# A conditioned two-layer decoder on eight cores: one condition vector instead of three as TensorE rows in the scan, sixteen row blocks as early VectorE columns

## The edit

Vectors 3 and 4 are no longer row blocks. The scan has one row block ahead and one in each round, for vector 2 alone, in the three places of `cring`. Their sixteen blocks go in front of the column blocks (the host lays them out transposed). Early columns grow from 30 to 44, with two of them loaded into `scan_cols` without a wait, and late ones from 58 to 60. The bias of columns 24 to 39 is added in an operation of its own after the w_out stage.

```diff
-PE_COLS = 40
-FIRST_COLS = 40
-EARLY_COLS = 30
+PE_COLS = 24
+FIRST_COLS = 24
+EARLY_COLS = 44
...
-LATE_VECTORS = (2, 3, 4)
+LATE_VECTORS = (2,)
 ROWS_N = KC * len(LATE_VECTORS)
-ROWS_AHEAD, ROWS_ROUND = 3, 3
+ROWS_AHEAD, ROWS_ROUND = 1, 1
...
-GLU_COLS, OUT_COLS, QUERY_COLS = (2, 1, 1, 1, 1, 1, 1, 1), (1, 1, 1, 1, 1, 1, 1, 1), (1, 1, 1, 1, 1, 1, 1, 0)
+GLU_COLS, OUT_COLS, QUERY_COLS = (2, 1, 2, 1, 2, 1, 2, 1), (1, 2, 1, 2, 1, 2, 1, 1), (2, 2, 2, 2, 2, 2, 2, 1)
 BEFORE_GLU, BEFORE_QUERY = 4, 2
...
-PHASE_COLS = (0, 3, 4, 4, 3)
+PHASE_COLS = (0, 3, 4, 5, 4)
...
-        ROW_PLACES = [5, 6] + [(0, 1, 2, 3, 4, 7, 8)[k % 7] for k in range(ROWS_N - 2)]
-        EARLY_PLACES = [9, 10, 11, 12, 13, 14, 15, 16, 1, 2, 3, 4, 0, 17, 18, 19, 20, 12, 13, 14, 15, 16, 17, 18, 19, 20, 12, 13, 14, 15]
+        ROW_PLACES = [k % OWN_COLS for k in range(ROWS_N)]
+        EARLY_PLACES = [3, 4] + list(range(9, 21)) + ([3, 4] + list(range(12, 21))) * 3
+        EARLY_PLACES = EARLY_PLACES[:EARLY_COLS]
...
-            rows(2, 3, 4, 5, 6)
+            rows(0, 1, 2)
...
-            rows(0, 1)
             for n in range(AT["w_in"] + SLOTS, AT["w_glu"] + SLOTS):
                 load_block(n)
-            rows(*range(7, ROWS_N))
+            rows(*range(3, ROWS_N))
...
-            sp.wait_ge(s_cdone, CRING_USED)
+            sp.wait_ge(s_rpe, ROWS_N)
             load_columns(OWN_COLS)
...
             dve.wait_ge(s_cvec, 2 + len(LATE_VECTORS))
-            do(v.tensor_tensor(cond[:, 16:40], bank[2][:, 0:24], bcond[:, 16:40], ALU.add))
+            do(v.tensor_tensor(cond[:, 16:PE_COLS], bank[2][:, 0:PE_COLS - 16], bcond[:, 16:PE_COLS], ALU.add))
             for m in range(8):
                 residual("w_out", 2, m)
                 early_columns(OUT_COLS[m])
+            dve.wait_ge(s_cdone, 40 - PE_COLS)
+            do(v.tensor_tensor(cond[:, PE_COLS:40], cond[:, PE_COLS:40], bcond[:, PE_COLS:40], ALU.add))
             scales(FFN0)
```

More of the change, by code:

```diff
@@ L442, in build @@
                        [("early", _n) for _n in range(EARLY_COLS) if EARLY_PLACES[_n] == _k] for _k in range(len(PLACES))]
[L443 to L447, removed]
+        s_rowin = s_cond[:OWN_COLS]
         s_early = {_k: signal for _k, signal in zip(
-            sorted(set(EARLY_PLACES), reverse=True), s_got + [sem(f"s_early{_k}") for _k in range(4)])}
+            sorted(set(EARLY_PLACES), reverse=True), s_got + [sem(f"s_early{_k}") for _k in range(1)])}
         early_got = [sum(1 for _k in EARLY_PLACES if s_early[_k] is signal) for signal in s_got]
@@ L464, in in_place @@
             if kind == "row":
-                return s_rowin[k], 16 * (2 if s_rowin[k] is s_turn_places else use + 1)
+                return s_rowin[k], 16 * (use + 1)
             return s_early[k], 16 * (use - row_users(k) + 1)
@@ L1988, in lay_out @@
         "time_d": np.ascontiguousarray(np.broadcast_to(np.arange(STEPS_N, dtype=f), (P, STEPS_N))),
-        "w_cond0": np.ascontiguousarray(w_cond.reshape(KC, P, 16, D)[:, :, 0:5].transpose(2, 0, 1, 3)).reshape(40, P, D),
+        "w_cond0": np.ascontiguousarray(w_cond.reshape(KC, P, 16, D)[:, :, 0:3].transpose(2, 0, 1, 3)).reshape(24, P, D),
         "w_cond": np.ascontiguousarray(cond_rows[FIRST_COLS:]),
```

## What the kernel has to compute

```python
cond = (silu(c) @ w_cond + b_cond).reshape(B, 16, 1024)      # w_cond: 1024 x 16384, 64 MB
# layer 0
h = modulate(rmsnorm(x, norm_mix[0]), cond[0], cond[1])
y = s5_mixer(h, ...)     # w_in, state space scan, gelu, gate with w_glu, w_out
x = x + cond[2] * y
h = modulate(rmsnorm(x, norm_ffn[0]), cond[3], cond[4])
x = x + cond[5] * peer(h, w_q0, sub_keys0, u0, v0)   # 8 heads x top 16 of 16384 experts per token
# shared keys and values (cond[12], cond[13]); layer 1: window attention, then peer
# with cond[6..11]; at the end the final norm with cond[14], cond[15]
```

## The kernel as it stood

| | before |
|---|---|
| median of 3 runs | 1047.71 us (1042.96 to 1047.98) |
| profiled execution, its own time | 1041.95 us |
| its span on the slowest core (core 5) | 1040.1 us |
| spans of the cores 0 to 3 | 960.8 to 993.4 us |
| spans of the cores 4 to 7 | 1029.4 to 1040.1 us |
| PE, DVE, POOL, ACT busy | 55%, 58%, 47%, 13% |
| DMA | 304.93 MB, mean 293 GB/s |
| chain that ended last | DMA 39%, PE 25%, issue 17%, DVE 10%, POOL 6% |

### One profiled run, no edit

How to read it: one execution, slowest core, us unless ns; L and a number is a source line. 1 busy time by engine, 2 the same in 40 slices (tenths; PEclk the granted TensorE clock), 3 DMA queues, 4 the chain that set the end, 5 groups by cost and what they waited for, 6 DMA issues and landing times.

```text
span 1040.1 us, 10791 instructions; the slowest of 8 cores (960.8 to 1040.1 us)
## 1 busy us (share of the span) xinstructions
PE 573.6 (55%) x3904; PEld 274.8 (26%) x3904; DVE 605.0 (58%) x1349; ACT 138.3 (13%) x255; POOL 494.0 (47%) x431
## 2 busy tenths in 40 slices
PE   4795769878104950487039700576345766700496
PEld 1584547866101210212022200111111113400112
DVE  7867525573878248743759246933990037598901
ACT  6456001122101000100011000000000011110000
POOL 3100002110687668676867646757786100058870
PEclk9998867989556985698559955798579985655698
DMA  8974746998999999999999999999989966889994
GB/s 277 313 235 124 214 138 220 294 336 265 328 338 328 331 331 332 338 326 334 337 339 325 331 332 331 322 334 323 315 266 331 335 202 231 275 299 338 310 295 152
DMA packets 85013, 304.93 MB, mean 293 GB/s; under 512 B 10592, under 2 KB 11232, under 8 KB 84576
## 3 DMA queue, kind: packets, MB, share of 16 engines
q0 software_dynamic: 59616, 216.03, 63.1%
q1 hardware_dynamic: 24624, 87.50, 25.2%
q10 hardware_dynamic: 720, 0.71, 0.2%
HBM read 305.12 MB, written 0.13 MB: 293 GB/s over the span
## 4 chain that ended last, share of the span: by engine, by line
DMA 39%; PE 25%; issue 17%; DVE 10%; POOL 6%; ACT 2%; SPq 0%; POOLq 0%; DVEq 0%; ACTq 0%
DMA big<-v_tab,big 18%; DMA big<-u_tab,big 17%; POOL big L669 6%; PE upper L1740 6%; PE lower L1515 4%; DMA big<-w_cond 3%; PE lower L1608 3%; PE inner L1620 2%; PE lower L1569 2%; PE upper L1653 1%; PE upper L1648 1%; DMA ring<-w_glu 1%; DVE big L1279 1%; DMA ring<-w_out 1%; DVE pT_before L1279 1%
## 5 line engine op out<-in xcount | busy, mean ns | idle before, releaser
L1740 PE MATMUL upper<-big 128*32 128x512 f32 x768 | 286.7, 641 | 323.5 <-DVE big L1289 278.7
L669 POOL DMA_INDIRECT big<-u_tab,big x192 | 231.2, 1204 | 244.2 <-DVE big L1259 144.0
L669 POOL DMA_INDIRECT big<-v_tab,big x192 | 233.5, 1216 | 81.0 <-issue 44.9
L1740 PEld LDWEIGHTS upper<-big 128*32 128x32 f32 x768 | 67.0, 114 | 533.7 <-DVE big L1289 280.6
L1279 DVE SCALAR_TENSOR_TENSOR big<-big 128x1024 bf16<-128x1024 f32 x96 | 117.6, 1225 | 141.0 <-DMA big<-u_tab,big 139.8
L1279 DVE SCALAR_TENSOR_TENSOR pT_before<-big 128x1024 bf16<-128x1024 f32 x96 | 117.4, 1223 | 36.1 <-DMA big<-u_tab,big 34.9
L476 POOL DMA_DIRECT2D big<-w_cond x25 | 13.4, 536 | 165.3 <-PE inner L1620 116.0
L1515 PE MATMUL lower<-big,ring 128*128 128x160 f32 x384 | 60.4, 316 | 10.4 <-ACT big L714 4.8
L1297 DVE COPY big<-upper 128x512 f32<-128x512 f32 x2 | 1.4, 691 | 104.8 <-PE upper L1740 104.8
L1515 PEld LDWEIGHTS lower<-big,ring 128*128 128x128 f32 x384 | 56.7, 201 | 14.7 <-issue 5.3
L866 ACT COPY big<-upper 128x512 f32<-128x512 f32 x10 | 5.5, 588 | 248.6 <-PE upper L1740 248.6
(11 more groups left out here) (305 smaller groups left out, 750.9 us busy)
## 6 DMA issues: line engine op xcount, KB each, us to landing
cring<-w_cond SPq DMA_DIRECT2D x32, 512.0 KB, 8.3
cond_late<-w_cond SPq DMA_DIRECT2D x28, 512.0 KB, 9.2
big<-w_cond POOLq DMA_DIRECT2D x25, 512.0 KB, 9.7
big<-w_cond SPq DMA_DIRECT2D x24, 512.0 KB, 8.5
ring<-w_in SPq DMA_DIRECT2D x8, 512.0 KB, 9.9
ring<-w_glu SPq DMA_DIRECT2D x8, 512.0 KB, 5.3
ring<-w_out SPq DMA_DIRECT2D x8, 512.0 KB, 7.9
ring<-peer_wq SPq DMA_DIRECT2D x8, 512.0 KB, 8.9
```

The lines of the kernel that those rows point to most:

```text
L669: nc.gpsimd.indirect_dma_start(gathered[:, n % GATHERS], None, (U_TAB if table == "u" else V_TAB)[g // SEEN], bass.IndirectOffsetOnAxis(id ...
L1740: done = mm(bank[SUM_BANKS[half]][part, :], spread[:, g % 2, s], gathered[:, k, half * 512:half * 512 + 512], start=s < QUAD, stop=s >= EX ...
```

## Timing with the edit

Run time went up by 0.6%.

| | before | after |
|---|---|---|
| median us (20 runs each, lowest to highest) | 1052.22 (1041.68 to 1061.55) | 1054.60 (1049.96 to 1060.04) |
| ratio after / before, 95% interval | | 1.006 (1.0032 to 1.0087) |
| profiled span, slowest core | 1040.1 us | 1049.3 us |
| profiled spans of cores 4 to 7, mean | 1036.5 us | 1041.7 us |
| end of the scan, mean of cores 4 to 7 | 165.0 us | 150.8 us |

The kernel got about 0.6% slower, some 6 us. The ratio leaves out executions in which four of the cores ran slow at a lower clock, so it isn't the quotient of the medians. The end of the scan, taken where VectorE's last operation in it starts, in one profiled execution, did come 14.2 us earlier; 90 us later the lead had turned into a lag of 5.4 us, and that lag is what stands at the end.

The account below looks back on a forecast made before the run. It took TensorE to bound the scan and DMA the product stage behind it and the gathers. Its terms, 22 - 22 + 3, gave about 3 us less; it predicted 1045 us, range 1031 to 1060, chance of faster 0.40.

Parts of the forecast that it names:

- the gain ahead of the gathers: Scan to first expert gathers: row blocks, vector turning and issue gaps removed from the chain, together 22 us.
- the debt behind it: Behind the scan: some 14 blocks, 7.3 MB, cost 22 us of full DMA, carried to the end except 3 us.
- TensorE sets the pace of the scan: Scan: TensorE sets the pace while DMA is half idle; row blocks hold about 16 us of the chain.
- Two thirds of 16 us of row blocks: Scan rounds: two of three row blocks in each round leave the chain, about 11 us saved.
- the small matmuls that turn the vectors: Turning the vectors: two thirds of its 4.73 us leave the chain, about 3 us saved.
- 8 of 16.6 us of "issue": Scan: TensorE's issue gaps, taken for instruction fetches behind row loads, give 8 us back as those loads fall.
- The debt is 14 blocks, 7.3 MB, 22 us: Behind the scan: some 14 blocks of 0.524 MB no longer travel in idle DMA time; 22 us at 336 GB/s.
- the idle fifth of the query products: Query products: DMA share of 0.81 in 26 us leaves room that absorbs 3 us of the debt.
- The rival that the forecast named: Scan: issue gaps stay, TensorE's clock falls; 14 us gain against 19 us debt, 1056 us; chance of slower 0.32.

## Review

### Why the prediction was wrong: the gain ahead of the gathers was counted 4 us too high and the debt behind it 4 us too low

The main cause of the measured +0.6% is that fourteen blocks of the condition weights stopped travelling in and ahead of the scan, where DMA has time to spare, and travelled in a stretch where DMA is full. On the cores 4 to 7 the bytes moved by the end of the scan fell from 35.2 to 27.5 MB (5.6 MB of it in the scan, where DMA is half idle, 2.1 MB ahead of 90 us, where it is idle for a fifth), and those between the scan and the first routing rose from 26.0 to 33.5 MB; that stretch grew from 84.2 to 103.8 us, 19.6 us, while the scan ended 14.2 us sooner. The difference, 5.4 us, stayed to the end: from routing on both kernels take 787 us. That it is a matter of bytes and not of the order of loads was shown by putting work off: with eight of the early columns moved into the gather stages routing started 11.3 us sooner and the kernel still took 1.0053 of the time before, and with fifteen loads that nobody waits for held back it took 1.0064. With the transfers of sixteen columns left out and VectorE's work kept, it took 0.9916. And with the sixteen columns used inside the scan, which brought 4.2 MB back ahead of the scan's end, it took 0.997 (0.9934 to 1.0006).

Step by step, what had been forecast:

- *TensorE sets the pace of the scan, so its end comes earlier.* Right: 165.0 to 150.8 us.
- *Two thirds of 16 us of row blocks are saved, 11 us.* Nearly: their part of the chain fell from 15.9 to 6.6 us, 9.3 us.
- *Another 3 us come from the small matmuls that turn the vectors.* Right: from the end of the scan to the first w_glu product it took 8.0 us before and 4.4 us after, 3.6 us less.
- *8 of 16.6 us of "issue" come back, because instruction fetches wait behind row loads.* The size was near, 6.1 us (16.8 to 10.7). That the gaps are instruction fetches is borne out: in the scans of the seven kernels all 54 gaps over 2 us ended 1.2 to 1.6 us after a 16 KB packet of instructions had landed. That they shrink because row loads are fewer isn't: with all row loads kept and only the matmuls narrowed to 16 columns, the gaps fell to 10.1 us as well, though at a lower clock. What shortened them stays open.
- *Left out:* with TensorE's rounds shorter, VectorE's own scan work came onto the chain with 2.8 us.
- *The debt is 14 blocks, 7.3 MB, 22 us.* Too small: from the first w_glu product to routing 33.0 MB travelled after and 23.1 MB before, 9.9 MB more, and DMA was busy there for 98.9 us instead of 68.8, 30.1 us more. The further 2.5 MB are nearly all in the stretch between the scan and the w_glu products, where 2.9 MB travelled before and 0.6 MB after.
- *3 us of it vanish in the idle fifth of the query products.* Right in kind, too small: DMA's idle time from the first w_glu product to routing fell from 7.4 to 0.6 us, 6.8 us.

So both sides of the sum were mis-sized. The first, 22 us of gain up to the w_glu products, was 17.8 us (173.0 to 155.2 us): row blocks and gaps gave 3.6 us less than counted, and VectorE's 2.8 us had been put at nothing, while pulses and outputs (1.7 us) and the turning (0.6 us) gave a little more. The second, 22 - 3 = 19 us of debt, was 30.1 - 6.8 = 23.3 us. That makes 5.5 us slower where 3 us faster had been forecast; the traces have 5.4 us, and the ratio is 1.006. The gain is the difference of one trace each, and the changed kernel and the three of its variants that leave its scan alone began w_glu at 154.4 to 158.0 us, so it is good to some 3 us. The rival that the forecast named had gaps that stay and a clock that falls, 14 us of gain against 19 us of debt; the gaps fell by 6.1 us and the clock didn't fall in the changed kernel (0.77 to 0.81 from 104 to 148 us, 0.73 to 0.81 before), so its 1056 us came near by another way.

The deeper mistake was to add a gain and a debt of different kinds. DMA is idle for only 51 us of the 787 behind the first routing, so the end is close to DMA's busy time for the bytes plus its idle time, and the question was whether that idle time would shrink. Up to routing it rose by 4.8 us, from 64.7 to 69.5 us, on the cores 4 to 7: the scan was 14 us shorter, but held 5.6 MB less, and ahead of 90 us DMA idled 5.7 us more, as 2.1 MB less were loaded there. Behind routing it rose by another 4.8 us, while the same bytes kept DMA busy for 4.4 us less in all, so the spans rose by 5.2 us. The account gives the direction, to within some 5 us: for the four changed kernels with all bytes the idle time went by +9.6, +8.6, +11.7 and -4.9 us against the kernel before (as changed, fifteen loads held back, eight columns later, columns in the scan), and the spans by +5.2, +7.0, +9.7 and -3.1 us. The Trainium skill ("DMA: Bandwidth & Descriptors", section "Issuing engines are not separate DMA queues") says that transfers of all issuing engines interleave on the same 16 DMA engines. The traces agree: in the last 18 us ahead of routing, on core 7, 2.30 MB of GpSimd's queue and 3.81 MB of SyncE's travelled side by side, and GpSimd's early columns, 1.2 us of work each, arrived 3 to 4 us apart.

### What to carry to other kernels

Where DMA is full for most of a kernel, price a change by DMA's idle time: cut the span at the ends of the stages, take the bytes and the idle time of each, and ask whether the idle total shrinks. Saving engine time in the one stage where DMA idles was worth nothing here, since the loads that filled that stage moved out with the work. An earlier start of the next stage is no gain by itself there either: here 11.3 us of it came to nothing.

### What the runs showed of the hardware

- With 32 of 48 row matmuls of the scan narrowed from 512 to 16 columns, and their weights and waits kept, the granted clock fell: from 104 to 148 us it was 0.50 to 0.58 on the cores 4 to 7, near the lower level of 1.2 GHz, and 0.73 to 0.81 in the kernel before. Pulses and outputs took 47.9 instead of 36.9 us. With two thirds of the row blocks gone altogether it was 0.77 to 0.81. What tells the two apart for the clock wasn't tried.
- Gaps of 1 to 5 us in TensorE's stream of small matmuls, for which the chain of waits names nothing, came in every kernel (9 to 17 us in a scan, mean of cores 4 to 7). By their timing they are waits for instructions: in 78 of 92 gaps over 1 us, and in all 54 over 2 us, a 16 KB packet of the instruction queue ended 0.9 to 1.6 us before TensorE went on. A scan of some 1600 matmuls takes 11 or 12 such packets, and most of them cost no gap or a short one.
